# Column groups with two blocks of output columns, and turned key weights as the moving operand, in a sparse and differential attention block on 8 cores

## What was changed

Two sides of a pair of blocks now take the two halves of TensorE's columns, with the same input tile (`own`, `d_values`, `pairs`), so an accumulated tile holds 1024 output columns, and four transposes turn it. FA and FB become the two sides of F; FO has one block of 1024 columns and two of 512 columns in sides of 256. In `keys_of_heads` the queries are stationary and the turned key weights move; the result is copied (`q_out`) and transposed (`q_turn`) two halves later, ahead of its split. The stream's order changes with the blocks, and the PX blocks lie nearer to each other.

```diff
 
-GATES_EARLY = 2
-GATES_RAW = 5
+GATES_RAW = 2
 STREAM = ([("C", 0, 3)]
-          + mixed_stream([("C", 0, 1), ("K", 0, 4), ("V", 0, 4)],
-                         [("Q", 2, 4), ("W1", 0, 4), ("Q", 3, 4), ("W1", 1, 4)])
-          + mixed_stream([("KT", d, 2) for d in range(DH)], [("Q", 0, 4), ("Q", 1, 4)] + [("G", n, 4) for n in range(GATES_EARLY)])
-          + [("G", n, 4) for n in range(GATES_EARLY, GATES_RAW)]
-          + [("PX", 0, 1), ("G", 5, 4), ("PX", 1, 1), ("G", 6, 4), ("PX", 2, 1), ("G", 7, 4), ("PX", 3, 1), ("UN", 0, 2), ("UN", 1, 2)]
-          + [("VD", n, 2) for n in range(DH)] + [("UN", 2, 2), ("UN", 3, 2)] + [("UD", n, 2) for n in range(4)]
-          + [("O", n, 4) for n in range(4)] + [(k, n, 4) for n in range(DFF // COLS) for k in ("FA", "FB")]
-          + [("FO", n, 11) for n in range(4)])
+          + mixed_stream([("C", 0, 1), ("K", 0, 4), ("V", 0, 4)], [("Q", 1, 8), ("W1", 0, 4), ("W1", 1, 4)])
+          + mixed_stream([("KT", d, 2) for d in range(DH)], [("Q", 0, 8), ("G", 0, 8)])
+          + [("G", 1, 8), ("G", 2, 4), ("PX", 0, 1), ("G", 2, 2), ("PX", 1, 1), ("G", 2, 2), ("PX", 2, 1), ("G", 3, 2), ("PX", 3, 1)]
+          + [("G", 3, 6), ("VD", 0, 4), ("VD", 1, 4), ("UN", 0, 4), ("UN", 1, 4), ("UD", 0, 4), ("UD", 1, 4), ("O", 0, 8), ("O", 1, 8)]
...
-                put(act, half, "qk_hi", (n, part))
-                put(dve, half, "qk_lo", (n, part))
-            put(pe, e, "d_scores", n)
-            put(dve, e, "d_z", n)
-            put(dve, e, "d_logits", n)
-            put(act, e + 1, "d_exp", n)
-            put(dve, e + 1, "d_scale", n)
+                put(act, half, "q_out", (n, part))
+                put(pe, half + 2, "q_turn", (n, part))
+                put(act, half + 2, "qk_hi", (n, part))
+                put(dve, half + 2, "qk_lo", (n, part))
+            put(pe, e + 2, "d_scores", n)
+            put(dve, e + 2, "d_z", n)
+            put(dve, e + 2, "d_logits", n)
+            put(act, e + 3, "d_exp", n)
+            put(dve, e + 3, "d_scale", n)
...
             def keys_of_heads(b, w, part):
 
-                d = b[1]
-                if d == 0:
-                    if part == 0:
-                        pe.wait_ge(turn_used, TAKEN_NO["Q", 3] + 1)
-                    pe.wait_ge(acc_free[part], len(KV))
+                d, n = b[1], NT * b[1] + part
+                if n == 0:
+                    pe.wait_ge(turn_used, TAKEN_NO["Q", 1] + 1)
+                if n < 2:
+                    pe.wait_ge(acc_free[n], len(KV))
                 else:
-                    pe.wait_ge(qk_lo_ready, NT * (d - 1) + part + 1)
-                for a in range(4):
-                    for side in range(2):
-                        c = (2 * a + side) * P
-                        t = mm(acc[part][:, a * P + side * OWN:a * P + (side + 1) * OWN], w[:, c:c + P],
-                               q_t[:, NH + 2 * d + side, :], start=True, stop=True)
+                    pe.wait_ge(q_out_ready, n - 1)
+                for side in range(2):
+                    t = mm(acc[n % 2][side * OWN:(side + 1) * OWN, :], q_t[:, NH + 2 * d + side, :], w[:, side * COLS:(side + 1) * COLS],
+                           start=True, stop=True)
                 return t
...
                 if b[1] == 0 and part == 0:
                     pe.wait_ge(y_ready, 8)
-                for a in range(4):
-                    kt = 4 * part + a
-                    rows = slice(a % 2 * OWN, (a % 2 + 1) * OWN)
-                    t = mm(ob[OWN_NO[b] % 2][rows, 0:DV], y[:, kt, b[1], :], w[:, a * DV:(a + 1) * DV], start=kt < 2, stop=kt >= KT - 2)
-                return t
-
-            def own(b, w, part, left):
-
                 for a in range(2):
                     kt = 2 * part + a
-                    rows = slice(a * OWN, (a + 1) * OWN)
-                    t = mm(ob[OWN_NO[b] % 2][rows, :], left[:, kt, :], w[:, a * COLS:(a + 1) * COLS],
-                           start=kt < 2, stop=kt >= TILES_OF.get(b[0], KT) - 2)
+                    for side in range(2):
+                        c = (2 * a + side) * DV
+                        t = mm(ob[OWN_NO[b] % 2][side * OWN:(side + 1) * OWN, 0:DV], y[:, kt, 2 * b[1] + side, :], w[:, c:c + DV],
+                               start=kt == 0, stop=kt == KT - 1)
                 return t
 
+            def own(b, w, part, left):
+
+                n = width(b)
+                for a in range(COLS // n):
+                    kt = COLS // n * part + a
+                    for side in range(2):
+                        c = (2 * a + side) * n
+                        t = mm(ob[OWN_NO[b] % 2][side * OWN:(side + 1) * OWN, 0:n], left[:, kt, :], w[:, c:c + n],
+                               start=kt == 0, stop=kt == TILES_OF.get(b[0], KT) - 1)
+                return t
+
...
-                for j in range(2 if b[0] in ("W1", "VD") else 4):
-                    t = mm(tw[:, j * OWN:(j + 1) * OWN], tw_in[n % 2][:, j * P:(j + 1) * P], twice[:, 0:OWN], start=True, stop=True)
+                        pe.wait_ge({"W1": hid_ready, "F": fu_ready, "FO": end_x}[last[0]], last[1] + 1)
+                for j in range(width(b) // P):
+                    if b[0] == "W1":
+                        t = mm(tw[:, j * OWN:(j + 1) * OWN], tw_in[n % 2][:, j * P:(j + 1) * P], twice[:, 0:OWN], start=True, stop=True)
+                    else:
+                        t = nc.tensor.transpose(tw[:, j * P:(j + 1) * P], tw_in[n % 2][:, j * P:(j + 1) * P], ident)
                 t.then_inc(turn_done, 1)
...
+            def q_turn_step(arg):
+
+                n = NT * arg[0] + arg[1]
+                pe.wait_ge(q_out_ready, n + 1)
+                pe.wait_ge(cst_landed, 16)
+                if n < 2:
+                    pe.wait_ge(acc_free[2 + n], len(KV))
+                else:
+                    pe.wait_ge(qk_lo_ready, n - 1)
+                for j in range(4):
+                    t = nc.tensor.transpose(acc[2 + n % 2][:, j * P:(j + 1) * P], q_out[n % 2][:, j * P:(j + 1) * P], ident)
+                t.then_inc(q_turned, 1)
+
...
+            def q_out_step(arg):
+                d, part = arg
+                n = NT * d + part
+                act.wait_ge(half_done, KT_HALVES[d][part] + 1)
+                if n >= 2:
+                    act.wait_ge(q_turned, n - 1)
+                A(q_out[n % 2][:, :], acc[n % 2][:, :], ACT.Copy).then_inc(q_out_ready, 1)
+
             def qk_hi_step(arg):
                 d, part = arg
-                if part == 0:
-                    if d == 0:
-                        act.wait_ge(blk_ready, 12)
-                    else:
-                        act.wait_ge(d_scores_done, d)
-                act.wait_ge(half_done, KT_HALVES[d][part] + 1)
-                A(qk_hi[:, tiles4(part), :], acc[part][:, :].rearrange("p (k n) -> p k n", k=4), ACT.Copy).then_inc(qk_hi_ready, 1)
+                n = NT * d + part
+                if n == 0:
+                    act.wait_ge(blk_ready, 12)
+                elif part == 0:
+                    act.wait_ge(d_scores_done, d)
+                act.wait_ge(q_turned, n + 1)
+                A(qk_hi[:, tiles4(part), :], acc[2 + n % 2][:, :].rearrange("p (k n) -> p k n", k=4), ACT.Copy).then_inc(qk_hi_ready, 1)
...
-                A(sig[:, tiles4(n), :], turned4(), ACT.Copy if n < GATES_RAW else ACT.Sigmoid).then_inc(turn_used, 1)
+                A(sides(sig, tiles8(n)), turned(4), ACT.Copy if n < GATES_RAW else ACT.Sigmoid).then_inc(turn_used, 1)
...
-            def fb_step(n):
-                v.wait_ge(turn_done, OWN_NO["FB", n] + 1)
+            def f_step(n):
                 v.wait_ge(silu_ready, n + 1)
-                V.tensor_tensor(fu[:, tiles4(n), :], turned4(), silu[:, :, :], ALU.mult).then_inc(fu_ready, 1)
+                V.tensor_tensor(fu[:, tiles4(n), :], turned(4)[:, :, 1, :], silu[:, :, :], ALU.mult).then_inc(fu_ready, 1)
 
             def fo_step(n):
...
-def blocks(w):
-
-    return [units(w[:, c:c + COLS]) for c in range(0, w.shape[1], COLS)]
+def pairs(a, b):
+
+    n = a.shape[1]
+    both = np.stack([a.reshape(-1, P, n), b.reshape(-1, P, n)], axis=2)
+    return both.reshape(-1, UNIT // (2 * n), P, 2 * n).transpose(0, 2, 1, 3).reshape(-1, P, UNIT)
+
+
+def columns(w, n=COLS):
+
+    return [pairs(w[:, c:c + n], w[:, c + n:c + 2 * n]) for c in range(0, w.shape[1], 2 * n)]
...
-        return w.reshape(2, 8, P, 2, HD).transpose(0, 4, 1, 3, 2).reshape(2, P, UNIT)
+        return w.reshape(2, 2, COLS, 2, HD).transpose(0, 4, 1, 3, 2).reshape(2, P, UNIT)
```

More of the change, by code:

```diff
@@ L73, in mixed_stream @@
     return pieces
-GATES_EARLY = 2
-GATES_RAW = 5
+GATES_RAW = 2
 STREAM = ([("C", 0, 3)]
-          + mixed_stream([("C", 0, 1), ("K", 0, 4), ("V", 0, 4)],
-                         [("Q", 2, 4), ("W1", 0, 4), ("Q", 3, 4), ("W1", 1, 4)])
-          + mixed_stream([("KT", d, 2) for d in range(DH)], [("Q", 0, 4), ("Q", 1, 4)] + [("G", n, 4) for n in range(GATES_EARLY)])
-          + [("G", n, 4) for n in range(GATES_EARLY, GATES_RAW)]
```

(179 more changed lines are left out.)

37 lines of the change are left out of this document (15 added, 22 removed).

## The program it belongs to

```python
h = rms_norm(x, norm_mix_g)                       # x: 512 x 2048, all float32
(q_n, kc, vc, ksl, vsl, kw, vw, g_n, q_d, k_d, v_d, g_m) = split(h @ w_in)
o_nsa = nsa_mixer(q_n, k_cmp, v_cmp, ksl, vsl, kw, vw, sigmoid(g_n), table)   # 8 heads, 2 groups
# diff attention, 4 heads: two maps each
a1 = masked_softmax(q1 @ k1.T * scale + bias); a2 = masked_softmax(q2 @ k2.T * scale + bias)
o_d = rms_norm((a1 - lam * a2) @ v, diff_head_g) * (1 - lam_init)
g_a, g_b = split(sigmoid(g_m))
x = x + (g_a * (o_nsa @ w_up_nsa) + g_b * (o_d @ w_up_diff)) @ w_out
a, b = split(rms_norm(x, norm_ff_g) @ w_ff_in)    # 2048 -> 2 x 5632
x = x + (silu(a) * b) @ w_ff_out                  # 5632 -> 2048
return rms_norm(x, norm_final_g)
```

## Baseline

| | before |
|---|---|
| time, median of 3 | 922.52 us (921.15 to 922.80) |
| profiled execution, time / span | 924.43 / 922.4 us |
| spans of the 8 cores | 917.7 to 922.4 us |
| TensorE busy | 782.3 us (85%) |
| VectorE, ScalarE busy | 140.3, 148.4 us |
| DMA moved, mean | 278.32 MB, 302 GB/s |
| chain of waits | DMA of the stream 45%, PE 51% |
| TensorE clock in 40 slices | `8999999999999999999999999999999999999898` |
| DMA in 40 slices | `8997598766778997999999999999999999999993` |

### Profiler output for the unedited kernel

One profiled execution on the slowest core, in us unless ns is written; L12 is line 12 of the kernel. 1 busy time (PEld: TensorE's weight loads), 2 busy tenths in 40 slices (PEclk: granted clock), 3 DMA queues, 4 the chain that ended last, 5 costly groups with the idle time before them and its releaser, 6 DMA issues.

```text
span 922.4 us, 8828 instructions; the slowest of 8 cores (917.7 to 922.4 us)
## 1 busy us (share of the span) xinstructions
PE 782.3 (85%) x3840; PEld 406.0 (44%) x3840; DVE 140.3 (15%) x264; ACT 148.4 (16%) x250; POOL 7.2 (1%) x16
## 2 busy tenths in 40 slices
PE   7999999999999999999987776776767776675876
PEld 6766777776677446555422222221222222121322
DVE  2443241112121323222100200000000000000001
ACT  2472112121111333412100100000000000000000
POOL 1000010000000000000000000000000000000000
PEclk8999999999999999999999999999999999999898
DMA  8997598766778997999999999999999999999993
GB/s 258 335 331 232 184 231 271 231 225 203 223 253 265 311 350 251 309 338 341 342 326 344 344 342 333 342 344 339 336 341 341 342 336 339 342 340 336 341 336 142
DMA packets 39701, 278.32 MB, mean 302 GB/s; under 512 B 4643, under 2 KB 4643, under 8 KB 7152
## 3 DMA queue, kind: packets, MB, share of 16 engines
q1 hardware_dynamic: 38592, 273.76, 88.8%
q0 software_dynamic: 1072, 4.01, 1.8%
HBM read 277.17 MB, written 0.58 MB: 301 GB/s over the span
## 4 chain that ended last, share of the span: by engine, by line
PE 51%; DMA 45%; ACT 1%; SPq 1%; DVE 0%; issue 0%; DVEq 0%
DMA raw<-in_stream 45%; PE ob L586 17%; PE acc L522 12%; PE misc L700 5%; PE tw L671 4%; PE acc L549 3%; PE acc L567 2%; PE ob L534 2%; PE ob L578 2%; PE acc L770 1%; PE acc L738 1%; ACT x_nat L857 1%; PE acc L724 0%; PE acc L712 0%; PE acc L756 0%; PE misc L790 0%
## 5 line engine op out<-in xcount | busy, mean ns | idle before, releaser
L586 PE MATMUL ob<-raw,xg 128*64 128x512 f32 x704 | 175.0, 616 | 76.2 <-DMA raw<-in_stream 76.1
L586 PEld LDWEIGHTS ob<-raw,xg 128*64 128x64 f32 x704 | 42.4, 138 | 190.1 <-DMA raw<-in_stream 146.6
L586 PE MATMUL ob<-raw,fu 128*64 128x512 f32 x352 | 89.0, 627 | 36.8 <-DMA raw<-in_stream 36.5
L586 PE MATMUL ob<-raw,own_f 128*64 128x512 f32 x384 | 93.0, 605 | 0.0
L671 PEld LDWEIGHTS tw<-cst,tw_in 128*128 128x128 f32 x424 | 52.5, 194 | 41.3 <-issue 39.7
L586 PEld LDWEIGHTS ob<-raw,fu 128*64 128x64 f32 x352 | 21.6, 139 | 97.7 <-DMA raw<-in_stream 73.9
L671 PE MATMUL tw<-cst,tw_in 128*128 128x64 f32 x424 | 60.1, 284 | 0.7 <-ACT tw_in L902 0.7
L522 PE MATMUL acc<-h_hi,w_lo 128*128 128x512 f32 x128 | 51.9, 406 | 6.0 <-DVE h_lo L1046 5.8
L522 PE MATMUL acc<-h_lo,w_hi 128*128 128x512 f32 x128 | 50.8, 397 | 0.0
L522 PE MATMUL acc<-h_hi,w_hi 128*128 128x512 f32 x128 | 50.6, 395 | 0.0
L846 ACT ACTIVATE w_hi<-raw 128x1024 fp32r<-128x1024 f32 x32 | 33.4, 1053 | 92.3 <-PE acc L522 77.4
(11 more groups left out here) (183 smaller groups left out, 680.4 us busy)
## 6 DMA issues: line engine op xcount, KB each, us to landing
raw<-in_stream SPq DMA_DIRECT2D x248, 1024.0 KB, 30.7
raw<-in_stream SPq DMA_DIRECT2D x8, 512.0 KB, 24.9
x_nat<-in_x_rows SPq DMA_DIRECT2D x2, 2048.0 KB, 38.7
x_t<-in_x_turned SPq DMA_DIRECT2D x3, 1024.0 KB, 21.8
bias<-bias_d POOLq DMA_DIRECT2D x4, 512.0 KB, 18.8
own_nat<-in_own_rows POOLq DMA_DIRECT2D x1, 1024.0 KB, 12.4
x_t<-in_x_turned SPq DMA_DIRECT2D x2, 256.0 KB, 9.6
x_t<-in_x_turned SPq DMA_DIRECT2D x1, 512.0 KB, 11.0
```

The costliest lines, as they stand in the source:

```text
L586: t = mm(ob[OWN_NO[b] % 2][rows, :], left[:, kt, :], w[:, a * COLS:(a + 1) * COLS], start=kt < 2, stop=kt >= TILES_OF.get(b[0], KT) - 2)
```

## Timing with the edit

Faster: a run takes 1.1% less time than it did.

The changed kernel takes 911.65 and 912.43 us, and its ratio to the kernel before is 0.9887 (0.9866 to 0.9908), about 10.4 us less. Two more executions, of 971 and 972 us, had cores at a lower clock; such executions are left out of every time and ratio here.

A forecast was written before the change was run, and what follows sets the result against it. TensorE was taken as the limit up to 468 us, with the stream gapless from about 370 us and its last byte ending the kernel. Saved 14 us, less 8, plus 0.7, some 6.5 us: 916.0 us, range 911.5 to 920.5.

The forecast's parts named there:

- TensorE work counts only up to the last hold of the stream: Whole kernel: TensorE work counts only up to about 370 us; turning saved later (UN, UD, O, F, FO) gains nothing.
- Cheaper turns of Q and G: Q and G blocks: eleven turns at 1.1 us become about five of 0.65 us, saving 8 us.
- The turned key weights: Key stage, 16 halves: 30.7 us become about 25 us with wide matmuls plus 64 transposes, saving 6 us.
- PX blocks near to each other: At PX 3: six G units moved behind it hold the stream 8 us more, 0.7 us of it offset.
- The end behind the last landing: Kernel's end: the narrower last block gives about 0.3 us, within the noise.
- The other side, 925 us: Key halves: copy and second turn make TensorE wait 0.6 us in each of 16, PX clump costs 8 us; slower, chance 0.05.

## Review

### Why the prediction was right, and which term was too large

The main cause of the gain: up to about 390 us TensorE is almost always busy and holds the weight stream back (a slot is filled again only when TensorE has read it), and the change takes TensorE work out of that stretch. By 400 us the mean core has moved 2.8 MB more (108.6 against 105.8 MB), which at 340 GB/s is 8.2 us, and from 400 to 500 us another 0.2 MB, 0.7 us; the shorter end behind the last landing gives 0.9 us, and the rest of the 10.4 us, 0.6 us, lies within the spread of the runs and of the stream's rate. The forecast gain was 6.5 us: 14 us of work saved ahead of the last hold of the stream, less 7.3 us given back by the new place of the PX blocks.

**TensorE work counts only up to the last hold of the stream: right.** With the turns behind it done as two sets of ordinary matmuls again (some 28 us of TensorE work) the changed kernel lost 2 us, with an interval that holds 0. With the turns of the Q and G blocks done so (7.0 us of work ahead of the end of PX 3) it lost 7.2 us.

**Cheaper turns of Q and G, 8 us: right.** The 7.2 us above is that term: a turn as two sets of matmuls costs 1.98 us, about what two turns of 512 columns cost before (2 x 1.03). By the prediction's own figures, eleven turns of 1.1 us less five of 0.65, it should have read 8.9 us. A turn takes 0.59 us instead of 1.03 us, and 1024 columns instead of 512. The Trainium skill, "Perfetto Trace Analysis", section "Transposes", says to use a transpose and not an ordinary matmul for turning. Here the trace agrees: a transposed tile of 128 by 128 float32 is one record of 0.16 us of busy time, a matmul against a unit matrix is two records, and 0.26 us where such matmuls were put back (128 columns moved) or 0.28 us in the kernel before (64 moved).

**The turned key weights, 6 us: right.** The prediction made the queries stationary, moved 512 columns of key weights at a time, and paid for that with a copy and 64 transposes. With the old form alone put back the kernel lost 6.2 us. In the chain of waits 29.7 us of TensorE became 13.8 us of matmuls and 9.4 us of transposes.

**PX blocks near to each other, 7.3 us given back: the direction and the place right, the size too large. This is the step that failed.** The same order in the kernel before made it 4.6 us slower (ratio 1.0050, 1.0033 to 1.0066), and the blocks apart again in the kernel after made it 3 to 4 us faster. The prediction took it that the end of PX 3 on TensorE comes 10.5 us earlier and six units of 3.1 us earlier in the stream, and both held: it came 10.3 us earlier and six units short. What it missed lies in the kernel before. There the stream was taken to run without a gap from 370 us, since its DMA share was 0.95 to 0.99, but its rate was 305, 320 and 324 GB/s in the three stretches to 400 us and 341 only then. The raw slots were nearly all full there as well: a unit landed 9 to 15 us after its issue between 380 and 404 us, with three to five units in flight, and about 31 us in the tail, with ten. So the kernel before was losing stream in those 30 us that the sum did not charge to it: (36 + 21 + 17) GB/s x 10 us = 0.74 MB, or 2.2 us. That covers most of the 2.7 us between 7.3 and 4.6. The kernel before with its PX blocks near bears it out: from 370 to 410 us its rate was 238, 252, 309 and 305 GB/s, 2.6 MB or 7.6 us short of 341, which is the size of the prediction's term; less the 2.2 us that is 5.4 us on the two cores compared. This is worked out from the rates, and no run separates it.

A second reason is possible, and only observed: a held core can leave bandwidth to its neighbour. In the kernel after, core 0 and then core 1, one stretch each, counted from each core's own start:

```profile
340.00:350.00 10.00, 1.00 0.90 290
```

```profile
340.00:350.00 10.00, 1.00 1.03 374
```

Together 664 GB/s, and 336 + 333 = 669 in the ten us ahead. The other three pairs show the same split, but they lost more: 653, 644 and 628 GB/s together, after 689, 696 and 690. So a hold of one core is made up for in part at most. In the kernel before, in the same stretch, the neighbours of the held cores stayed at 338 to 341 GB/s. The Trainium skill, "HBM Reference", section "Specifications (TRN2)", says that the two cores of a domain share its bandwidth, and that each gets about 358 GB/s when both stream; here it is 340 in the tail, and 374 beside a held neighbour. No run changed one core alone, so how many us this gave back was not measured.

**The end behind the last landing, 0.3 us for the narrower last block: it was 0.9 us**, 0.22 in the copy and 0.67 in the turn, since a turn of 256 columns is two records instead of eight. The forecast of 916.0 us did not count it.

**The other side, 925 us, if the copy and the second turn made TensorE wait in each of the 16 key halves: did not come.** The chain of the kernel after runs from key half to key half through TensorE alone. One wait of 0.34 us appeared at PX 3 on core 1, for the split of its weights, in which ScalarE came late, behind a table load and the gate steps.

With the measured sizes the sum is 7.2 + 6.2 - 4.6 + 0.9 = 9.7 us, between the gains of the two runs of the changed kernel (9.0 and 10.4 us); the first two terms are good to about 2 us each, so that the sum closes so well is in part luck. The direction and the mechanism were right. The mis-sized term (2.7 us) and the uncounted end (0.9 us) made the forecast too cautious, and the two savings, put at 14 and measured at 13.4 us, were slightly too large.

### What to carry to other kernels

When a busy engine and a weight stream take turns in being the limit, find the last moment at which the stream is held, count only what lies ahead of it, and check every reordering against it: heavy blocks moved nearer to each other hold the stream although no work is added. Judge whether the stream is held by GB/s and by the time from issue to landing, not by the DMA share, which read 0.98 to 1.00 at 307 to 324 GB/s. The changed kernel with its PX blocks apart had the lowest ratio here (0.9855), though its interval overlaps that of the changed kernel.

### What the runs showed of the hardware

- Two float32 matmuls of 64 stationary columns side by side take 0.9 us for 512 moving columns, whether the two sides hold different input tiles (3.58 us for four halves before) or the same one (3.58 us after).
- A float32 transpose of 128 by 128 costs 0.15 us in a row of four (0.59 us). The granted clock stayed at 1.00, the level of 2.4 GHz, from 60 to 400 us of the kernel after, where they stand among the matmuls.
- At the very end, from 915 to 917.5 us, the granted clock of core 4 of the kernel before was 0.56, close to the lower level, after TensorE had been idle for 1.2 of the 3 us ahead; the 8 records there took 1.98 us. They took 1.12 us on cores 1, 0 and 3 of the same run, and 1.12 to 1.98 us in the kernel after. Core 1 of the kernel after had been idle for 1.1 of the 2.5 us ahead and kept 1.00, with 1.12 us. This 0.9 us comes and goes from core to core, and is no part of the gain.
